# Attention weights times values with the query rows on partitions and a column of ones in V

**Profiler page.** How to read it: one execution, slowest core, us unless ns; L and a number is a source line. 1 busy time by engine, 2 the same in 40 slices (tenths; PEclk the granted TensorE clock), 3 DMA queues, 4 the chain that set the end, 5 groups by cost and what they waited for, 6 DMA issues and landing times. The chain is left out here.

```text
span 1148.0 us, 14456 instructions
## 1 busy us (share of the span) xinstructions
PE 954.5 (83%) x5829; PEld 558.6 (49%) x5829; DVE 414.5 (36%) x900; ACT 278.8 (24%) x497; POOL 165.2 (14%) x187
## 2 busy tenths in 40 slices
PE   6999999778779999787689999999759996666840
PEld 4544444455565666321379999945523332222310
DVE  3213798445436685212042323112342111011106
ACT  4112211455535776401100000001200100000003
POOL 1100000121011334433400000000011120101013
PEclk9999999889879999988889999999769999989885
DMA  8222020123345996999853742077369999999945
GB/s 268 93 74 74 32 81 23 54 56 93 111 140 209 352 359 215 379 412 396 293 150 83 257 133 75 1 261 261 117 208 368 375 360 374 359 373 360 370 174 227
DMA packets 139265, 246.83 MB, mean 215 GB/s; under 512 B 12432, under 2 KB 104704, under 8 KB 130880
## 3 DMA queue, kind: packets, MB, share of 16 engines
q1 hardware_dynamic: 116944, 142.64, 37.1%
q0 software_dynamic: 21488, 101.05, 24.1%
q10 hardware_dynamic: 768, 2.23, 0.5%
HBM read 238.50 MB, written 15.77 MB: 221 GB/s over the span
## 5 line engine op out<-in xcount | busy, mean ns | idle before, releaser
L683 PE MATMUL bank<-ring,hT 128*128 128x512 f32 (+1 forms) x384 | 161.7, 576 | 0.0
L683 PEld LDWEIGHTS bank<-ring,hT 128*128 128x128 f32 x384 | 72.5, 193 | 79.7 <-issue 70.8
L2002 PE MATMUL bank<-early,obT 128*64 128x512 f32 x352 | 85.9, 637 | 23.3 <-DMA early<-in_w_e_up 21.9
L1269 ACT COPY kT_s<-bank 128x1024 f32<-128x1024 f32 (+1 forms) x90 | 85.6, 996 | 52.4 <-PE bank L1053 52.4
L1053 PEld LDWEIGHTS bank<-consts,ring 128*128 128x128 f32 x704 | 77.3, 142 | 40.8 <-ACT kT_s L1269 33.4
L1053 PE MATMUL bank<-consts,ring 128*128 128x128 f32 x704 | 89.0, 279 | 3.3 <-PEq L227 2.0
L2196 DVE TENSOR_TENSOR uT<-uT,bank 128x256 f32<-128x256 f32 x16 | 6.7, 421 | 205.4 <-ACT uT L2054 205.4
L2002 PEld LDWEIGHTS bank<-early,obT 128*64 128x64 f32 x352 | 28.0, 146 | 78.7 <-issue 55.1
L1542 PE MATMUL bank<-hT_hi,gate_w_hi 128*128 128x272 f32 x224 | 65.9, 294 | 0.0
L1542 PE MATMUL bank<-hT_hi,gate_w_lo 128*128 128x272 f32 x224 | 64.6, 288 | 0.0
L1542 PE MATMUL bank<-hT_lo,gate_w_hi 128*128 128x272 f32 x224 | 64.5, 288 | 0.0
(11 more groups left out here) (365 smaller groups left out, 1448.0 us busy)
## 6 DMA issues: line engine op xcount, KB each, us to landing
early<-in_w_e_gate SPq DMA_DIRECT2D x44, 512.0 KB, 9.0
early<-in_w_e_up SPq DMA_DIRECT2D x44, 512.0 KB, 9.4
early<-in_w_e_down SPq DMA_DIRECT2D x22, 1024.0 KB, 11.1
ring<-in_w_in SPq DMA_DIRECT2D x5, 2048.0 KB, 8.4
w_o<-in_w_e_gate SPq DMA_DIRECT2D x20, 512.0 KB, 8.9
w_o<-in_w_e_up SPq DMA_DIRECT2D x20, 512.0 KB, 9.1
uT<-in_w_e_down SPq DMA_DIRECT2D x10, 1024.0 KB, 11.2
gate_w<-in_w_in SPq DMA_DIRECT2D x14, 512.0 KB, 5.8
```

The lines of the kernel that those rows point to most:

```text
L683: last = nc.tensor.matmul(bank[:, n % 4, 0:WID[g]], s.hT[:, k, t * P:(t + 1) * P], w[:, gi % 2, k, 0:WID[g]], start=(k == 0), stop=(k == K ...
L1269: nc.scalar.copy(kT[:, n % 2, u, :], bank[:, u, :]).then_inc(kT_kept, 1)
L2002: last = nc.tensor.matmul(bank[half(u), 2, :], xT[:, slot % 2, k, half(u)], gate_up_at(s, slot)[:, u, k, :], start=(k == 0), stop=(k == KD ...
```

**Timings so far.**

- median of three runs: 1150.83 us (1149.86 to 1157.57)
- the profiled execution: 1149.86 us, its span in the profile 1148.0 us
- TensorE, matmuls busy: 954.5 us, 83% of the span
- VectorE busy: 414.5 us, 36%
- ScalarE busy: 278.8 us, 24%
- stage `prompt`, first to last instruction: 211.04 us to 318.23 us

**Task.**

```python
p = jax.nn.softmax(s_own, axis=-1).astype(v_own.dtype)
o = jnp.einsum('bqhk,bkhd->bqhd', p, v_own)
...
xp = xp + merge_branches(o_a, o_b, ga, gb, w_br_a[l], w_br_b[l], w_out[l])
```

**Change tried.** V is kept with 65 columns per head, the last of them 1. The product with V now takes the transposed probabilities as the stationary operand and V as the moving one, so that query rows are on partitions and column 64 of each head is the sum of its exponentials. `accum_out`, `spread` and the copy to `wide` go away. VectorE takes the reciprocals of the sums out of PSUM and multiplies into `on`, TensorE transposes `on` once per group (`turn_out`, four transposes into a bank that `turn` uses too), and ScalarE copies the result to `oaT` or `obT`.

```diff
-                        s.vbP = sq("vbP", [P, TP, H, HD])
-                        s.vaP = sq("vaP", [P, TP, 2, HD])
+
+                        s.vb1 = sq("vb1", [P, TP, H, HD + 1])
+                        s.va1 = sq("va1", [P, TP, 2, HD + 1])
...
-                                 s.vbP[:, t, :, :]).then_inc(vb_stored, 16)
+                                 s.vb1[:, t, :, 0:HD]).then_inc(vb_stored, 16)
...
+            nc.gpsimd.memset(s.vb1[:, :, :, HD:HD + 1], 1.0)
+            nc.gpsimd.memset(s.va1[:, :, :, HD:HD + 1], 1.0)
...
-                    nc.scalar.copy(s.vbP[:, t, :, :], src.rearrange("p (h d) -> p h d", d=HD)).then_inc(nat_ready, 1)
+                    nc.scalar.copy(s.vb1[:, t, :, 0:HD], src.rearrange("p (h d) -> p h d", d=HD)).then_inc(nat_ready, 1)
...
-                link(nc.vector.tensor_copy(s.vaP[:, t, :, :], b[:, KVW:2 * KVW].rearrange("p (a d) -> p a d", d=HD)))
+                link(nc.vector.tensor_copy(s.va1[:, t, :, 0:HD], b[:, KVW:2 * KVW].rearrange("p (a d) -> p a d", d=HD)))
...
-        sums, inv = sb("sums", [P, 2, PAIRS, 2]), sb("inv", [P, 2, PAIRS, 2])
-        wide = sb("inv_wide", [P, PAIRS, P])
+        inv = sb("inv", [P, 2, PAIRS])
+        on = sb("on", [P, 2, QW])
...
             def turn(m):
-                t = ITEMS[m][2]
+                g, _, t, j = ITEMS[m]
                 pe.wait_ge(exp_done, 2 * (m + 1))
                 if m >= 1:
                     pe.wait_ge(tr_kept, m)
+                if g >= 1:
+                    pe.wait_ge(oT_kept, g - 1 if j < 2 else g)
                 for half in range(2):
                     for c in range(t + 1):
                         last = nc.tensor.transpose(bank[:, 4 + half, c * P:(c + 1) * P],
@@ -813,48 +817,42 @@
                 g, kind, t, j = ITEMS[m]
                 pe.wait_ge(tr_kept, m + 1)
                 if j == 0 and g >= 1:
-                    pe.wait_ge(out_kept, g)
-                for c in range(t + 1):
-                    for half in range(2):
-                        v = s.vaP[:, c, half, :] if kind == "a" else s.vbP[:, c, 2 * j + half, :]
-                        last = nc.tensor.matmul(bank[half * HD:half * HD + HD, 6, j * P:(j + 1) * P], v,
-                                                probT[:, m % 2, half, c * P:(c + 1) * P],
+                    pe.wait_ge(on_ready, g)
+                for half in range(2):
+                    for c in range(t + 1):
+                        v = s.va1[:, c, half, :] if kind == "a" else s.vb1[:, c, 2 * j + half, :]
+                        last = nc.tensor.matmul(bank[:, 6 + half, j * (HD + 1):(j + 1) * (HD + 1)],
+                                                probT[:, m % 2, half, c * P:(c + 1) * P], v,
                                                 start=(c == 0), stop=(c == t))
                 last.then_inc(weighed, 1)
 
-            def spread(g):
-
-                pe.wait_ge(inv_ready, g + 1)
-                if g >= 1:
-                    pe.wait_ge(wide_kept, g)
+            def turn_out(g):
+                pe.wait_ge(on_ready, g + 1)
+                pe.wait_ge(tr_kept, min(PAIRS * (g + 1) + 2, n))
                 for j in range(PAIRS):
-                    for half in range(2):
-                        last = nc.tensor.matmul(bank[half * HD:half * HD + HD, 7, j * P:(j + 1) * P],
-                                                inv[:, g % 2, j, half:half + 1].to_broadcast([P, HD]), ident,
-                                                start=True, stop=True)
-                last.then_inc(wide_done, 1)
-
-            for m in range(n + 2):
+                    last = nc.tensor.transpose(bank[:, 4, j * P:(j + 1) * P], on[:, g % 2, j * P:(j + 1) * P], ident)
+                last.then_inc(oT_done, 1)
+
+            for m in range(n + 3):
                 if m < n:
                     scores(m)
                 if 1 <= m < n + 1:
                     turn(m - 1)
-                if m >= 2:
-                    if (m - 1) % PAIRS == 0:
-                        spread((m - 1) // PAIRS - 1)
+                if 2 <= m < n + 2:
                     weigh(m - 2)
+                if m >= PAIRS + 2 and (m - 2) % PAIRS == 0:
+                    turn_out((m - 2) // PAIRS - 1)
 
         @block.scalar
         def _(act):
             def exps(m):
-                g, _, t, j = ITEMS[m]
+                _, _, t, _ = ITEMS[m]
                 for half in range(2):
                     act.wait_ge(top_done, m + 1)
                     if m >= 3:
                         act.wait_ge(tr_done, m - 2)
                     nc.scalar.activation(prob[:, m % 3, half, 0:width(t)], bank[:, 2 * (m % 2) + half, 0:width(t)],
-                                         ACT.Exp, bias=ntop[:, m % 4, half:half + 1],
-                                         accum_out=sums[:, g % 2, j, half:half + 1]).then_inc(exp_done, 1)
+                                         ACT.Exp, bias=ntop[:, m % 4, half:half + 1]).then_inc(exp_done, 1)
 
             def keep_turned(m):
                 _, _, t, _ = ITEMS[m]
@@ -863,19 +861,19 @@
                     act.wait_ge(weighed, m - 1)
                 nc.scalar.copy(probT[:, m % 2, :, 0:width(t)], bank[:, 4:6, 0:width(t)]).then_inc(tr_kept, 1)
 
-            def keep_wide(g):
-                act.wait_ge(wide_done, g + 1)
-                if g >= 1:
-                    act.wait_ge(out_kept, g)
-                nc.scalar.copy(wide[:, :, :].rearrange("p j r -> p (j r)"), bank[:, 7, :]).then_inc(wide_kept, 1)
-
-            for m in range(n + 2):
+            def keep_out(g):
+                kind, t = GROUPS[g]
+                act.wait_ge(oT_done, g + 1)
+                nc.scalar.copy((s.oaT if kind == "a" else s.obT)[:, :, t * P:(t + 1) * P],
+                               bank[:, 4, :].rearrange("p (j r) -> p j r", j=PAIRS)).then_inc(oT_kept, 1)
+
+            for m in range(n + 3):
                 if m < n:
                     exps(m)
                 if 1 <= m < n + 1:
                     keep_turned(m - 1)
-                if m >= 2 and (m - 1) % PAIRS == 0:
-                    keep_wide((m - 1) // PAIRS - 1)
+                if m >= PAIRS + 2 and (m - 2) % PAIRS == 0:
+                    keep_out((m - 2) // PAIRS - 1)
 
         @block.vector
         def _(dve):
@@ -895,24 +893,21 @@
                     dve.wait_ge(exp_done, 2 * (m - 3))
                 nc.vector.reduce_max(ntop[:, m % 4, :], two[:, :, 0:width(t)], AX.X, negate=True).then_inc(top_done, 1)
 
-            def inverse(g):
-                dve.wait_ge(exp_done, 2 * PAIRS * (g + 1))
-                nc.vector.reciprocal(inv[:, g % 2, :, :], sums[:, g % 2, :, :]).then_inc(inv_ready, 1)
-
             def normalise(g):
                 kind, t = GROUPS[g]
-                dve.wait_ge(wide_kept, g + 1)
                 dve.wait_ge(weighed, PAIRS * (g + 1))
-                nc.vector.tensor_tensor((s.oaT if kind == "a" else s.obT)[:, :, t * P:(t + 1) * P],
-                                        bank[:, 6, :].rearrange("p (j r) -> p j r", j=PAIRS), wide[:, :, :], ALU.mult)\
-                    .then_inc(out_kept, 1)
+                if g >= 2:
+                    dve.wait_ge(oT_done, g - 1)
+                o = bank[:, 6:8, 0:PAIRS * (HD + 1)].rearrange("p a (j d) -> p a j d", d=HD + 1)
+                link(nc.vector.reciprocal(inv[:, :, :], o[:, :, :, HD]))
+                nc.vector.tensor_tensor(on[:, g % 2, :].rearrange("p (j a d) -> p a j d", a=2, d=HD), o[:, :, :, 0:HD],
+                                        inv[:, :, :].unsqueeze(3).to_broadcast([P, 2, PAIRS, HD]), ALU.mult)\
+                    .then_inc(on_ready, 1)
 
             for m in range(n + 2):
                 if m < n:
                     tops(m)
-                if m >= 2 and m % PAIRS == 0:
-                    inverse(m // PAIRS - 1)
-                if m >= 2 and (m - 1) % PAIRS == 0:
+                if m >= PAIRS + 1 and (m - 1) % PAIRS == 0:
                     normalise((m - 1) // PAIRS - 1)
```

More of the change, by code:

```diff
@@ L335, in project @@
         idx_done, relu_done, acc_done = sem("pj_idx_done"), sem("pj_relu_done"), sem("pj_acc_done")
+        v1_ready = sem("pj_v1_ready")
         chain_v = sem("pj_vector_chain")
@@ L755, in prompt @@
         ntop = sb("ntop", [P, 4, 2])
-        sums, inv = sb("sums", [P, 2, PAIRS, 2]), sb("inv", [P, 2, PAIRS, 2])
-        wide = sb("inv_wide", [P, PAIRS, P])
+        inv = sb("inv", [P, 2, PAIRS])
+        on = sb("on", [P, 2, QW])
         qk_done, top_done, exp_done = sem("pr_qk_done"), sem("pr_top_done"), sem("pr_exp_done")
         tr_done, tr_kept, weighed = sem("pr_tr_done"), sem("pr_tr_kept"), sem("pr_weighed")
-        inv_ready, wide_done, wide_kept = sem("pr_inv_ready"), sem("pr_wide_done"), sem("pr_wide_kept")
-        out_kept = sem("pr_out_kept")
+        on_ready, oT_done, oT_kept = sem("pr_on_ready"), sem("pr_oT_done"), sem("pr_oT_kept")
         chain_v = sem("pr_vector_chain")
```

**Predicted.** TensorE was taken to set the pace for the prompt stage's wide tiles. Product +8, spreading -11, accumulator reads -3, output transposes and wait +9 gave +3 us, +2 after narrow tiles hide some: 1153 us, range 1142 to 1161.

**Effect.** Slower: a run takes 1.4% more time than it did.

| | time | against the kernel before |
|---|---|---|
| before | 1152.32 us (1149.86 to 1157.57, 4 runs) | |
| changed | 1167.27 us (1165.14 to 1171.10, 4 runs) | 1.0136, interval 1.0086 to 1.0186 |
| changed, the profiled execution | 1170.29 us, span 1168.4 us | |

A forecast was written before the change was run, and what follows sets the result against it.

The forecast's parts named there:

- The product costs 8 us more: Prompt stage, product with V on TensorE: 320 instructions at an estimated 110 ns, 35 us instead of 26.7, about 8 us more.
- The load of 128 weight columns sets the rate, not the stream: Turned-round product on TensorE: each instruction fills 128 columns and streams 65, so the weight load should set its rate, estimated 110 ns.
- What the product costs more is paid nearly in full: Prompt stage, wide tiles: TensorE runs transposes, product and next scores without a gap, and the next exponentials wait for those scores.
- The spreading matmuls, 11 us, and the accumulator reads, 3 us, are saved, and the output transposes with their wait cost 9 us: Prompt stage: TensorE saves 11.3 us, ScalarE's reads 3 us; four transposes and a wait per group, eight times, add 9 us.
- The way to the other side: Prompt stage: product stays at 83 ns, wait ahead of output transposes hides; savings stand against 5 us of transposes, giving 1142 us.

**Why the prediction was wrong.**

Forecast was 1153 us, no change within 1%, with a range of 1142 to 1161 us; measured were 1167.3 us, 1.4% slower. **The main cause is the product with V: with full-width stationary operands its matmuls run one after the other, 112 ns apart, where before they ran in pairs, one for each half of the output partitions, with 109 ns from pair to pair. The busy time of the product rose from 26.7 to 45.5 us. When each product was split into two matmuls for the two halves of the output partitions, its busy time fell to 27.3 us and the kernel from 1167.3 to 1156.5 us, with nothing else of the change undone.** Two steps of the forecast failed: the size of the product's cost, and the gains that were to pay for it.

- *The product costs 8 us more.* This is the first step that failed: its busy time rose by 18.8 us. The rate forecast for the new form, 110 ns, was met within a burst (112). But it is a rate at full clock without the start of a burst, and it was set against 83 ns, busy time over count in the kernel before, taken for the rate; that average holds the start of each short burst and the stretches at half clock. Within a burst at full clock that kernel's instructions went at 55 ns. Set like against like, bursts of 16, 12 and 8 instructions at full clock took 1.90, 1.45 and 1.00 us instead of 1.10, 0.88 and 0.66, eight of each: 13.7 us, and by estimate about 15 with the shortest ones. The rest of the 18.8 us went with the lower clock.
- *The load of 128 weight columns sets the rate, not the stream.* For the new form this was right: with 128 columns streamed instead of 65 the starts stayed 112 ns apart. It does not follow that the load alone counts. With loads of 64 columns and 128 streamed, one head after the other in the kernel before, neighbours within a head were 109 ns apart; with loads of 64 and 65 streamed, 58 ns from pair to pair. Halving only one of the two brought nothing, halving both brought half. The Trainium skill, "TensorE: Matmul & The Clock Gate", section "LDWEIGHTS (loading the stationary operand)", gives a load as the number of columns over 1.2 in ns, so by estimate about 107 ns for 128 and 53 for 64. The trace agrees within 10%, with 112 and 58. The Trainium skill, "TensorE: Matmul & The Clock Gate", section "Part 3: Packing small matmuls — row/col tiling", says that matmuls with few output rows run concurrently when their outputs go to different partitions of PSUM. That is what the kernel before had, with 6 or 7 ns between the two starts of a pair, and what the split gave back.
- *What the product costs more is paid nearly in full.* Not so. Before, TensorE waited 18.7 us in the stage for copies of the probabilities. The forecast passed over this wait: it counted from the transposes on, and the 1.16 us ahead of them on the same turn were left out. A rise of 5.5 us, made in the kernel before by reordering its loops, cost 0.1% (-0.1 to 0.4%). With the whole change TensorE was busy 15.0 us more in the stage and idle 3.5 us less, and the stage was 11.5 us longer: the old wait went, to 0.7 us, but new ones came, 8.3 us of them ahead of the output transposes. That the cost was forecast too small and its payment too full are two errors that partly cancel: undoing the product's form was worth 10.8 us in the whole kernel.
- *The spreading matmuls, 11 us, and the accumulator reads, 3 us, are saved, and the output transposes with their wait cost 9 us.* This is the second step that failed. With the product split, and so at its old price, these terms should have left the kernel about 5 us under the one before; it was 4 us over it. The work did change as forecast: 11.3 us of matmuls went, 6.4 us of transposes and an 8.3 us wait for the copy came, and ScalarE was busy 5.6 us less, while its wait for the maxima rose by 11.4 us. But it was not worth what it was priced at. With the product split and the output transposes behind the next scores, TensorE was busy 4.2 us less than before in the stage (81.5 against 85.6) and idle nearly 3 us more (25.3 against 22.6), at mean clocks of 0.92 and 0.89: most of what it no longer did became waiting. Hiding the wait ahead of the output transposes, with the product as the change has it, gave 1.0142 against 1.0136, so that wait is not what makes the kernel slower. No run took out the spreading matmuls or the reads alone, and the cost of the product and the gains meet in the same idle time, so how the miss divides between the two steps is not settled.
- *Nothing was said of the clock.* In the changed kernel's profile the last 30 us of the stage ran at 1.2 GHz; the mean clock of the stage was 0.84, against 0.89 before. The same kernel with wider streams met 0.97 and took 114.2 us for the stage instead of 119.7. The whole executions say the same. At a mean clock of 0.921 to 0.925 the middle execution took 1153.2 us before (13 of the 33 executions run with the experiments), 1161.9 us with the change (5 of 20) and 1156.2 us with the product split (5 of 10). So about 9 of the 15 us are there at an equal clock, and the product's form is worth 6 of them. The other executions of the changed kernel ran at clocks down to 0.906 and took up to 1176.6 us, those of the kernel before at 0.917 at the least. Whether the change makes a low clock likelier, or only meets the same low clock with more work on TensorE, was not separated.

The way to the other side that the forecast named was a product that goes through at its old price and a wait that hides. Both were then made, and together they gave 1155.1 us, not the 1142 that it set for them. These 13 us are the second step again. Why this kernel is still 0.3% over the one before, though its prompt stage was 106.8 us in the profile against 108.2, stays open; its ten executions had mean clocks of 0.915 to 0.923, those of the kernel before on the same chip 0.917 to 0.931.

**What to carry to other kernels.**

Two neighbouring matmuls with 64 output rows each, one for each half of the output partitions, took together what one with 128 output rows took (109 and 112 ns), so before turning a product round, count what such pairs lose. Compare forms by the distance of starts within a burst at the same granted clock, never by busy time over count of a whole stage. Before pricing more or less work on an engine, look for its waits in the same stage: work added beside them can cost nothing (5.5 us here cost 0.1%), and work removed can turn into waiting (4.2 us less here, nearly 3 of them idle). Moving an instruction to hide its wait can move the wait to whoever needs its result, so follow the result too.

**What the runs showed of the hardware.**

The granted clock could stay at 1.2 GHz through a long busy stretch: in the changed kernel from 300 to 308 us the profile counts TensorE as busy for all 8 us, and the clock stayed at 0.50, as it did to the end of the stage at 330 us. The Trainium skill, "TensorE: Matmul & The Clock Gate", section "What's actually happening", says that activity releases the throttle; in this stretch the trace shows no release, with TensorE busy as the profile counts it. When the changed kernel's output transposes and the copy of their result were both moved behind the next item's work, a gap of 3.07 us on TensorE was followed at once by matmuls of nearly twice the duration.

The distance of starts of float32 matmul instructions at full clock: 112 ns with a stationary operand of 128 columns, whether 65 or 128 columns were streamed; 109 ns with 64 and 128, for the same half of the output partitions; 58 ns with 64 and 65. An instruction for the other half started 6 or 7 ns after its neighbour and added nothing to these distances. With all of one half first and then all of the other the mean was (1.58 - 0.273) / 15 = 87 ns: 109 within each half, and 52 to 57 around the change from one to the other, where the two still overlapped.
